# Decay differences of a Mamba-2 scan moved from VectorE to ScalarE, in one layer of a hybrid diffusion backbone

**Profile.** One profiled execution on the slowest core, in us unless ns is written; L12 is line 12 of the kernel. 1 busy time (PEld: TensorE's weight loads), 2 busy tenths in 40 slices (PEclk: granted clock), 3 DMA queues, 4 the chain that ended last, 5 costly groups with the idle time before them and its releaser, 6 DMA issues.

```text
span 2207.2 us, 27594 instructions
## 1 busy us (share of the span) xinstructions
PE 1989.5 (90%) x10090; PEld 1232.7 (56%) x10090; DVE 1227.8 (56%) x1999; ACT 496.2 (22%) x577; POOL 152.3 (7%) x214
## 2 busy tenths in 40 slices
PE   5778999999999999998999798998988999888988
PEld 2357777788787878786778533333333333333333
DVE  2456788888888888887786623332223333322224
ACT  3123333333333333334445300000000000000000
POOL 0000000000000000000592100000000000000000
PEclk9788999999999999999999899999999999999999
DMA  9958576767676767678663699999999999999997
GB/s 351 311 172 241 161 220 182 221 182 221 183 219 186 215 192 215 188 224 298 209 210 133 243 423 426 428 427 426 425 427 425 427 426 427 427 425 426 426 425 286
DMA packets 294717, 666.68 MB, mean 302 GB/s; under 512 B 13504, under 2 KB 188000, under 8 KB 261008
## 3 DMA queue, kind: packets, MB, share of 16 engines
q1 hardware_dynamic: 285728, 639.45, 77.6%
q0 software_dynamic: 7984, 26.40, 3.6%
q10 hardware_dynamic: 960, 0.23, 0.1%
HBM read 655.40 MB, written 10.65 MB: 302 GB/s over the span
## 4 chain that ended last, share of the span: by engine, by line
DMA 29%; PE 20%; SPq 1%; DVE 1%; issue 1%; ACT 0%; DVEq 0%
DMA wt<-in_moe_w_up 28%; PE bank L1826 12%; PE bank L1683 5%; PE bank L1851 1%; SPq L527 1%; SPq L520 1%; PE bank L1790 0%; PE bank L1791 0%; DMA raw<-in_ssm_w_out 0%; PE bank L1742 0%; PE bank L1808 0%; DVE wlo L961 0%; PE bank L1783 0%; PE bank L1735 0%; DVE x L1460 0%
## 5 line engine op out<-in xcount | busy, mean ns | idle before, releaser
L1826 PE MATMUL bank<-wt,xe 128*64 128x512 f32 x1984 | 465.7, 624 | 82.8 <-DMA wt<-in_moe_w_up 82.8
L1460 DVE TENSOR_TENSOR x<-x,bank 128x512 f32<-128x512 f32 x256 | 158.5, 681 | 536.1 <-PE bank L1808 536.1
L1580 PE MATMUL bank<-hTh,whi 128*128 128x256 f32 (+1 forms) x1264 | 409.1, 344 | 16.2 <-ACT whi L704 13.8
L1581 PE MATMUL bank<-hTl,whi 128*128 128x256 f32 (+1 forms) x1264 | 402.0, 338 | 0.0
L1826 PEld LDWEIGHTS bank<-wt,xe 128*64 128x64 f32 x1984 | 163.8, 143 | 381.5 <-issue 381.5
L1580 PEld LDWEIGHTS bank<-hTh,whi 128*128 128x128 f32 x1264 | 242.4, 192 | 48.1 <-ACT whi L704 15.5
L1581 PEld LDWEIGHTS bank<-hTl,whi 128*128 128x128 f32 x1264 | 242.5, 192 | 23.9
L1585 PE MATMUL bank<-hTh,wlo 128*128 128x256 f32 (+1 forms) x1264 | 236.1, 340 | 20.6 <-DVE wlo L951 20.6
L1851 PE MATMUL bank<-wt,hdn 128*64 128x512 f32 x1024 | 226.8, 595 | 1.4 <-DVE hdn L1472 1.4
L1585 PEld LDWEIGHTS bank<-hTh,wlo 128*128 128x128 f32 x1264 | 199.9, 194 | 47.1 <-DVE wlo L951 22.9
L704 ACT ACTIVATE whi<-raw 128x2048 fp32r<-128x2048 f32 x80 | 153.1, 1913 | 303.8 <-DMA raw<-in_ssm_w_in 301.6
(11 more groups left out here) (304 smaller groups left out, 1836.1 us busy)
## 6 DMA issues: line engine op xcount, KB each, us to landing
wt<-in_moe_w_gate SPq DMA_DIRECT2D x64, 2048.0 KB, 16.7
wt<-in_moe_w_up SPq DMA_DIRECT2D x64, 2048.0 KB, 21.1
wt<-in_moe_w_down SPq DMA_DIRECT2D x64, 2048.0 KB, 18.5
raw<-in_ssm_w_in SPq DMA_DIRECT2D x80, 1024.0 KB, 6.1
raw<-in_ada_w SPq DMA_DIRECT2D x70, 1024.0 KB, 6.2
raw<-in_ssm_w_out SPq DMA_DIRECT2D x32, 1024.0 KB, 5.1
fr<-in_ada_w SPq DMA_DIRECT2D x26, 1024.0 KB, 11.5
bc<-cum_d POOLq DMA_DIRECT2D x32, 512.0 KB, 4.8
```

What stands on the lines that cost most here:

```text
L1460: dve.tensor_tensor(x1[:, tt, cols], x1[:, tt, cols], banks[(1, 3, 6, 7)[nb]][:, :], ALU.add).then_inc(s_acc2, 1)
L1580: pe.matmul(bank[:, 0:width], wh[:, k, :], hTh[:, k, 0:width], start=(k == 0), stop=False)
L1581: last = pe.matmul(bank[:, 0:width], wh[:, k, :], hTl[:, k, 0:width], start=False, stop=False)
L1826: last = pe.matmul(banks[0][SLOTS * h:SLOTS * h + SLOTS, :], rows[:, k, :], wt[2 * q + h][:, FF * i:FF * i + FF], start=(k == 0), stop=(k ...
```

**Old kernel.**

- median of 3 executions: 2205.7 us (2204.92 to 2208.37)
- the profiled execution's own time: 2208.73 us
- its span in the profile: 2207.2 us
- PE (TensorE matmul) busy: 1989.5 us, 90%
- PEld (TensorE weight load) busy: 1232.7 us, 56%
- DVE (VectorE) busy: 1227.8 us, 56%
- ACT (ScalarE) busy: 496.2 us, 22%
- POOL (GpSimd) busy: 152.3 us, 7%
- DMA: 302 GB/s over the span

**Task.**

```python
def step(state, inp):
    x_, la, dt_, b_, c_ = inp
    cum = jnp.moveaxis(jnp.cumsum(la, axis=1), 1, -1)
    seg = cum[..., :, None] - cum[..., None, :]
    decay = jnp.where(tri, jnp.exp(jnp.where(tri, seg, 0.0)), 0.0)
    cb = jnp.einsum("bign,bjgn->bgij", c_, b_)
    w = cb[:, :, None] * decay * dt_t[..., None, :]
    y = jnp.einsum("bgrij,bjgrp->bigrp", w, x_)
    y = y + jnp.einsum("bign,bgrpn->bigrp", c_, state) * jnp.exp(jnp.moveaxis(cum, -1, 1))[..., None]
    ...
```

**Change tried.** The 16 differences go from VectorE to ScalarE. There the input is scaled by -1 and the column is the bias of the activation, so that `relu(column - bc)` stands in `wts`, which is minus the old value; the exponential then takes a scale of -1. `decays` waits for `bc` and `tokg` itself, in the second half also for the `y_chunk`s that read `wts` and `ce`, and signals `s_seg` itself. In step 0 the tanh of the last chunk of the group before moves ahead of `decays`. In the last section, which has no projection, that tanh already stood ahead.

```diff
             def decays(s, hf):
                 i = 2 * s + (hf + 1)
-                act.wait_ge(s_seg, i)
-                act.activation(wts[:, :, :], wts[:, :, :], ACT.Exp).then_inc(s_expw, 1)
                 act.wait_ge(s_bc, 32 * i)
+                act.wait_ge(s_tg, s + 1)
                 if hf == 1:
                     for h in range(2):
                         act.wait_ge(s_y[h], GC * s + 2)
+                for d in range(2):
+                    for r in range(HALF):
+                        q = d * HALF + r
+                        j0, j1 = (tokg[:, 2 + j, d, HALF * hf + r:HALF * hf + r + 1] for j in range(2))
...
+                        for (o0, o1, i0, i1), cj in ((a, j0), (b, j1)):
+                            last = act.activation(wts[:, q, o0:o1], bc[:, q, i0:i1], ACT.Relu, scale=-1.0, bias=cj)
+                last.then_inc(s_seg, 1)
+                act.wait_ge(s_seg, i)
+                act.activation(wts[:, :, :], wts[:, :, :], ACT.Exp, scale=-1.0).then_inc(s_expw, 1)
                 act.activation(ce[:, :, :], bc[:, :, :], ACT.Exp).then_inc(s_ebc, 1)
...
+                    if n == 0 and ssd and w:
+                        tanh_of(s, NCH - 1)
                     if ssd and n in (0, 4):
                         decays(s, n // 4)
                     if n > 0 and w:
                         tanh_of(g, n - 1)
-                    if n == 0 and ssd and w:
-                        tanh_of(s, NCH - 1)
...
-            def differences(s, hf):
...
-                            last = dve.tensor_scalar(wts[:, q, o0:o1], bc[:, q, i0:i1], cj, 0.0, ALU.subtract, ALU.min)
-                last.then_inc(s_seg, 1)
...
                     if ssd and w and n == 4:
                         finish(s, 0)
                         finish(s, 1)
-                        differences(s, 1)
...
                         dve.tensor_copy(cT2[:, :], cT[:, :]).then_inc(s_ct2, 1)
-                        dve.wait_ge(s_tg, s + 1)
-                        differences(s, 0)
                     if not w and n == 4:
                         finish(s, 0)
                         finish(s, 1)
-                        differences(s, 1)
```

More of the change, by code:

```diff
@@ L776, in decays @@
                         act.wait_ge(s_y[h], GC * s + 2)
+                for d in range(2):
+                    for r in range(HALF):
+                        q = d * HALF + r
+                        j0, j1 = (tokg[:, 2 + j, d, HALF * hf + r:HALF * hf + r + 1] for j in range(2))
+                        if d == 0:
+                            a, b = (0, 2 * P, 0, L), (2 * P, WC, P, L)
+                        else:
+                            a, b = (0, P, 0, P), (P, WC, 0, L)
+                        for (o0, o1, i0, i1), cj in ((a, j0), (b, j1)):
[3 more added lines that the diff above has]
+                act.activation(wts[:, :, :], wts[:, :, :], ACT.Exp, scale=-1.0).then_inc(s_expw, 1)
                 act.activation(ce[:, :, :], bc[:, :, :], ACT.Exp).then_inc(s_ebc, 1)
```

**After the run.** About level: a run takes 0.27% more time than it did.

The changed kernel is slower, by a little: ratio 1.0027 of the time before, 95% interval 1.0021 to 1.0034. The medians over 20 executions each are 2210.02 us (2207.79 to 2214.44) and 2203.71 us (2201.23 to 2208.37); by the ratio that is 0.0027 x 2203.7 = 5.9 us. The profiled execution of the changed kernel took 2209.78 us with a span of 2208.2, the one of before 2208.73 with 2207.2. So the one execution of before that the rows ahead of the prediction show lay 5 us above its median, and that of the change at its median. Two single traces can't show a difference of 6 us in their spans; the steps inside them can be compared all the same.

What follows compares the result with a forecast made beforehand. TensorE was taken to set the pace, with only its 5 us of stops per period to change. Groups' 7.98 us plus the last section's 0.65 gave 8.6 us slower (16 R - 85): 2205.7 to 2214.3 us, range 2206 to 2223.

Steps and rivals of the forecast that it cites:

- second stop: TensorE's wait at 528.97 in each later group, where the `y_chunk` waits for weights and `ce`; 2.33 us before, forecast near 2.4.
- R: ScalarE's time from the first relu to the start of the exponential, in each half; forecast 5.86 us.
- The bounds: Limits on ScalarE's relu-to-exponential time: 4.40 us without a column price, 7.42 without overlap; the Trainium skill gives 5.80.
- First half: Step 0, groups 1 to 7: VectorE's drain behind `conv_first` comes 1.23 us later, or R - 4.63, delaying TensorE equally.
- first stop: TensorE's wait at 494.42 for VectorE's wlo, before the low-halves pass; 2.68 us before, forecast near 3.3.
- the new one ahead of x0: A new TensorE stop of about 0.6 us, because `conv_hi` of x0 comes some 1.4 us later.
- Second half, up to the second stop: Step 4: exponential later by 1.26 us, or 2R - 10.46, in five groups, 0.84 in groups 1 and 2; includes the 1.23.
- From the second stop to the period: Group period grows as much as the second exponential is late, from 109.4 to near 110.6 us; 5 x 1.26 + 2 x 0.84.
- Last section: After the groups: turn store 0.22 us later in the first half, exponential 0.43 later in the second, together 0.65.
- Faster because ScalarE is quick: Rival: R below 5.3 shortens the stops; at 4.40 it wins 13.5 us, so 2192; chance 0.10.
- Paid in full: Rival: ScalarE's extra time counts 16 times, 34 us slower, 2239; chance 0.07.
- Absorbed: Rival: slack in VectorE's chain hides the first delay, no change, 2205.6; chance 0.18, with R a little under 5.60.

Runs made afterwards that it cites:

- split_relu: Changed kernel with each 128x256 relu cut into two of 128x128, 24 instructions instead of 16; ratio 1.0134 to the kernel before (2236.48 us).
- change_no_tanh: Changed kernel with the last chunk's tanh moved back behind the exponentials; ratio 1.0035 to the kernel before, 7.7 us slower (2212.49 us).
- half0_relu: Kernel before with only the first half's differences on ScalarE, and the early tanh; ratio 1.0026, 5.7 us slower (2211.23 us).
- change_again: Changed kernel run once more unaltered, for a second trace; ratio 1.0025 to the kernel before (2209.61 us).
- tanh_only: Kernel before with only the last chunk's tanh moved ahead of `decays`; ratio 0.9977, 5.1 us faster (2201.59 us).
- half1_relu: Kernel before with only the second half's differences on ScalarE, tanh at its old place; ratio 0.9985, 3.3 us faster (2202.62 us).
- shared_halves: Against the kernel before: direction 0's differences on VectorE, direction 1's as ScalarE relus, an exponential for each, early tanh; ratio 0.9832, 37.0 us faster (2166.67 us).
- ce_late_before: Kernel before with the early tanh and the exponential into `ce` moved to steps 1 and 5; ratio 0.9852, 32.6 us faster (2172.20 us).
- shared_ce_late: Differences shared between VectorE and ScalarE, early tanh, and exponential into `ce` late as well; ratio 0.9769 to the kernel before, 50.9 us faster (2152.25 us).

**Why the prediction was right, and where it missed.**

The forecast was +8.6 us, and +5.9 [4.6, 7.5] was measured; the sign, the range and the mechanism of the first half held; what follows the second stop did not.

- **R, the term that was mis-sized.** Forecast 5.86, measured 5.69 in the first half and 512.83 - 507.17 = 5.66 in the second. To the end of the last relu it took 5.66 where 5.61 + 0.09 = 5.70 was worked out (the prices taken from L755 hold to 1%), but the wait for ScalarE's own semaphore cost 0.03 us, not 0.16. The 0.16 was taken from VectorE, and ScalarE does not show it. With R = 5.69 the prediction's own sum is 16 x 5.69 - 85.1 = 5.9 us. The rule itself, 16 us per us of R, is what `split_relu` measured. That the sum lands on the measured value is partly luck, since what it says of the periods, below, missed.
- **The bounds.** One relu alone took 497 and 389 ns. The Trainium skill ("ScalarE: Activation LUTs", What ACT_TABLE_LOAD costs) puts them at 280 ns + 0.833 ns per element, so 493 and 387: the trace agrees to 1%. The measured R of 5.69 is below both the estimate by the page (5.80) and the one from rows.
- **First half.** The drain was forecast 1.23 later and came 1.25 later. VectorE stands 10.11 us ("some 10"), the first stop is 3.33 ("near 3.3"), the new one ahead of x0 0.38 where 0.6 was said. Right in kind; `change_no_tanh` with 0.90 there shows that this stop is on the same queue. With the shorter R alone the drain would be 1.06 late. The other 0.19 are two small terms: the first relu starts 458.88 - 458.58 = 0.30 behind the start of the copy of `tokg`, where 0.23 was taken, and the drain 469.96 - 469.05 = 0.91 behind the start of `conv_first`, where 0.79 was taken.
- **Second half, up to the second stop.** This held, with the shorter R. In group 3 the exponential starts 512.83 - 458.58 = 54.25 us behind the copy of `tokg`, where it was 513.41 - 460.03 = 53.38: +0.87. Forecast was +1.26, and with the R of this half its own rule gives 2 x 5.66 - 10.46 = 0.86. The end of the second stop moves by the same 0.87 (528.39 - 458.58 = 69.81 against 528.97 - 460.03 = 68.94), in groups 4 to 6 of these two traces by 0.5 to 0.8.
- **From the second stop to the period.** Missed. The step that failed is that the period grows by as much as the exponential is late, to 110.6, with a second stop near 2.4 (the count of 5 x 1.26): it takes TensorE's clock to be the same in both kernels. From the end of the second stop to the next copy of `tokg` it took 568.06 - 528.39 = 39.67 us in group 3, where it was 569.33 - 528.97 = 40.36, and 39.3 to 39.7 against 40.3 to 40.4 in groups 3 to 6. Their periods are 109.0 to 109.5, no longer than the 109.2 to 109.5 of before. There the stretch at 1.2 GHz behind the second stop is gone, and the comparison of one group with and without it prices that at 0.8 to 0.9 us, not at the whole 1.7. The longer stretch behind the first stop costs next to nothing, since VectorE's chain ends the second stop. `half0_relu` shows both cases, from the end of the first stop on, group 3 and group 4:

```profile
495.70:530.00 34.30, 33.16 (x220) 28.90 (x220) 28.73 (x47) 14.40 (x11) 2.18 (x4) 0.92 0.75 225
605.50:640.00 34.50, 31.35 (x220) 26.98 (x220) 29.03 (x48) 14.40 (x11) 2.18 (x4) 1.00 0.74 223
```

The second stop ends 34.72 us behind the first in group 3, at 0.92, and 34.62 in group 4, at 1.00; what differs is its length, 1.55 and 2.32. Where the changed kernel keeps the stretch behind the second stop, the period is longer than before: 110.20 in group 2 against 109.60 and 109.46, and 109.84 in group 6 of `change_again` against 109.21 and 109.12, so by 0.6 to 0.7 us where 0.84 and 1.26 were forecast. Group 7 of the first trace of the change does not keep it (granted 1.00 from 964 to 972 us) and is 0.2 longer all the same, in the second trace 0.8 shorter; and group 1 does not fit, since in the first trace of before it has no stretch at all and its 110.16 is longer than the 109.23 of the trace that has two. So the clock has a part in the short periods, by one kernel's groups with and without the stretch; no run changed the clock alone.
- **Last section.** Forecast +0.65. From the last copy of `tokg` to TensorE's product with the one-hot matrix of the routing (L1783, with the change L1772) it took 232.6 and 232.7 us in the two traces of before, and 234.8 and 236.1 with the change. But `tanh_only`, whose lists there are those of before, took 234.3, and `half1_relu` 235.2. So 2 us there come and go without the change, and the 0.65 could not be read.
- **Where the 5.9 us lie.** Only in part settled. In the two traces of each kernel the seven periods take the same time (764.0 us on average for both), while the timed executions differ by 5.9 us. What the spans differ by on average, 1.8 us, lies behind the groups (2.7 in the last section, 0.7 after it) and ahead of them (-1.7). For the other kernels the single traces do show it in the groups: 769.4 us in `half0_relu`, 758.9 in `tanh_only`, 787.1 in `split_relu`, against the 764.0. The stretches at 1.2 GHz fall differently from trace to trace, at 0.8 to 0.9 us each, and how often the timed executions save the second one can't be read. So `split_relu` and `half0_relu` show that the relus in ScalarE's list cost time, but not that the 5.9 us of the change are the terms of the sum. Nor is it settled why the points of the two halves sum to +2.4 and not to +5.9.
- **The rivals.** Faster because ScalarE is quick: wrong, R is 5.69 and not below 5.3. Paid in full (+34): wrong, +5.9. Absorbed: the seven periods of the traces look like that one (765.4 against 764.7), the timing excludes it (the interval begins at 1.0021) and so does `split_relu`. The Trainium skill ("ScalarE: Activation LUTs", Rules for kernel authors) wants relu, max and min on VectorE. The rows here bear it out in sign: 5.66 us for the 16 on ScalarE, 3.76 on VectorE, a factor of 1.5 for float32. But `shared_halves` beats either engine alone, with 2.88 and 1.93 us at the same time.
- **Not in the sum.** The early tanh. I costed it inside R - 4.63 and saw it as the offset of a loss. Alone it is a gain of 5.1 us [3.1, 6.8], so the kernel before could be bettered by those two lines, and against that better kernel the relus cost 11 us.

**What to carry to other kernels.**

Moving a short elementwise job between engines is worth what happens to the interval from its release to the first instruction behind it that somebody else waits for, times the places where it recurs; the 61 us of busy time that VectorE was freed of did not show in the time. So first take out of that in-order queue what nobody waits for yet (the exponential into `ce`: 1.8 us at 14 places, and (0.9977 - 0.9852) x 2204 = 27.6 us won, the clock's part in it included), then split the job between the two engines so that they work side by side. A stop of TensorE that goes away can take a 1.2 GHz stretch behind it along, so measure the gain; don't infer it from the stop's length.

**What the runs showed of the hardware.**

- ScalarE waiting for its own semaphore: 0.03 us after the end of the instruction that signals it (5.66 to 5.69, and 7.14 to 7.16), where VectorE shows 0.16.
- Small relus with scale and column bias overlap: 497 and 389 ns alone, 0.354 us from start to start on average over a chain of both sizes, and 7.14 / 24 = 0.298 for 128 columns only.
- Clock: most stops of TensorE of 2.0 to 2.7 us are followed by a stretch at 1.2 GHz (about 1.7 us of clock lost), and the one of 3.33 us at 494.21 by a longer loss (0.62 granted over 8 us). But the length of the stop alone does not decide: behind 2.57 us in group 1 of the kernel before, 2.08 us in group 7 of the change and 3.36 us in group 4 of `half0_relu` the full clock stays, and in `split_relu` one stop of 0.96 us is followed by such a stretch:

```profile
754.64 0.39 PE L1570 MATMUL bank<-hTh,whi 128*128 128x256 f32 x1 [0.96 <-ACT whi L704]
```

```profile
754.50:762.50 8.00, 7.51 (x48) 7.31 (x48) 7.88 (x5) 2.86 (x4) 0.00 (x0) 0.79 0.41 131
```

- In `ce_late_before` and `shared_ce_late`, whose stops in the period shown are 0.97 us at most, that period is at 1.00 throughout.
- A stretch at 1.2 GHz need not cost what it loses: behind the second stop 0.82 and 0.87 of 1.7 us reached the period, and 2.7 us lost behind a first stop (0.92 over 34.3 us) moved the end of the second by 0.1.
